# Two reorderings in a hybrid attention step: a later residual split on VectorE, and applying before scoring on TensorE

### Which function is being tuned?

```python
SEQ, D_MODEL, HEAD_DIM, TOPK_MAX = 4096, 1024, 64, 256
H_A = H_B = 8; KVH_A = KVH_B = 2; H_IDX, D_IDX = 4, 64

def project(x, norm_g, w_in, qn_a, kn_a, qn_b, kn_b):
    h = rms_norm(x, norm_g)
    p = h @ w_in
    qa, ka, va, ga, qb, kb, vb, gb, qi, ki, wi = jnp.split(p, SPLIT_POINTS, axis=-1)
    # q and k of both groups are normed per head
    ...

def dsa_attend(q, qi, wi, k_all, v_all, ki_all, t_pos, topk, rel_bias):
    r = jax.nn.relu(jnp.einsum('bqhe,ble->bqhl', qi, ki_all))
    score = jnp.einsum('bqhl,bqh->bql', r, wi)
    score = jnp.where(adm, score, -jnp.inf)
    _, idx = lax.top_k(score, topk)
    kg = k_all[bi, idx]
    vg = v_all[bi, idx]
    s = jnp.einsum('bqhgd,bqkhd->bqhgk', q, kg) * (HEAD_DIM ** -0.5)
    s = jnp.where(valid, s + bias, -jnp.inf)
    w = jax.nn.softmax(s, axis=-1)
    return jnp.einsum('bqhgk,bqkhd->bqhgd', w, vg)

def merge(oa, ga, ob, gb, w_out):
    y = jnp.concatenate([oa * jax.nn.silu(ga), ob * jax.nn.silu(gb)], axis=-1)
    return y @ w_out
# x + merge(...), and the new keys, values and indexer keys, are returned
```

### What does the change do?

In stage one the two splits of a tile are placed at slot 11 of VectorE's table of estimated times instead of at 10.3, so they stand later among the tests. In stage two TensorE applies the step before right after the transposes, and then computes the scores and turns the gates that are placed in this step; before, these came first.

```diff
@@ -1013,7 +1013,7 @@
                             yield us_at(t, slot)
                             sum_heads(t)
                         if slot == 11 and t < TILES:
-                            yield us_at(t, 10.3)
+                            yield us_at(t, slot)
                             split_q(t)
                             split_k(t)
                 yield FAR_AWAY - 1
@@ -1632,14 +1632,14 @@
             for n in range(N_JOBS):
                 for g in range(n_steps(n)):
                     turn(n, g)
+                    if last is not None:
+                        apply(*last)
+                    last = (n, g)
                     for kind, m, j in PLACED[n, g]:
                         if kind == "score":
                             score(m, j)
                         else:
                             turn_gate(m, j)
-                    if last is not None:
-                        apply(*last)
-                    last = (n, g)
             apply(*last)
             turn_gate(TILES - 1, 1)
```

### What did one profiled run look like?

One profiled execution on the slowest core, in us unless ns is written; L12 is line 12 of the kernel. 1 busy time (PEld: TensorE's weight loads), 2 busy tenths in 40 slices (PEclk: granted clock), 3 DMA queues, 4 the chain that ended last, 5 costly groups with the idle time before them and its releaser, 6 DMA issues. The chain is left out here.

```text
span 5149.3 us, 78325 instructions
## 1 busy us (share of the span) xinstructions
PE 4358.7 (85%) x26505; PEld 2723.9 (53%) x26505; DVE 3487.5 (68%) x6644; ACT 3454.5 (67%) x6887; POOL 1618.2 (31%) x1358
## 2 busy tenths in 40 slices
PE   6767777777677786877689999989999999989999
PEld 3434443434333343434366777767777777754444
DVE  1266778888797898989477777786676768625111
ACT  1578888988787797873388888868788885520100
POOL 1345566667657856777310000000000000000000
PEclk9888889888788888888799999999999999999999
DMA  6211111100011111101421111011010010034423
GB/s 142 68 44 44 37 38 36 38 30 34 27 40 40 37 36 41 41 32 44 155 72 61 43 45 44 28 53 39 26 42 25 28 40 24 12 113 138 115 97 102
DMA packets 201975, 276.98 MB, mean 54 GB/s; under 512 B 50496, under 2 KB 134176, under 8 KB 201056
## 3 DMA queue, kind: packets, MB, share of 16 engines
q1 hardware_dynamic: 198624, 271.81, 16.9%
q10 hardware_dynamic: 2960, 0.17, 0.0%
HBM read 156.73 MB, written 114.16 MB: 53 GB/s over the span
## 5 line engine op out<-in xcount | busy, mean ns | idle before, releaser
L595 PE MATMUL bank<-w,x 128*128 128x512 f32 (+1 forms) x2848 | 1248.7, 594 | 23.9 <-DVE w L940 12.9
L1042 DVE TENSOR_SCALAR_CACHE_REDUCE ties<-score,cand 128x512 int8<-128x512 f32 (+13 forms) x448 | 1110.6, 2479 | 123.1 <-POOL score L916 107.8
L595 PEld LDWEIGHTS bank<-w,x 128*128 128x128 f32 x2848 | 573.1, 205 | 607.2 <-issue 541.4
L806 ACT ACTIVATE act_junk<-score,a_cand,a_sign 128x384 int8<-128x384 f32 (+13 forms) x420 | 879.4, 2094 | 14.0
L613 PE MATMUL bank<-kiT,qi 128*128 128x512 f32 (+3 forms) x1136 | 400.4, 495 | 409.6 <-DVE kiT L960 204.2
L1832 DVE CUSTOM_DVE_ANT_0 row<-bank,mask 128x512 f32<-128x512 f32 (+3 forms) x1024 | 622.6, 639 | 180.5 <-PE bank L1571 179.4
L1538 POOL TENSOR_TENSOR near_bias<-table,mask 128x2048 f32<-128x2048 f32 (+1 forms) x32 | 129.5, 4047 | 1789.8 <-DVE part L1832 1773.7
L1766 ACT ACTIVATE pT<-bank 128x512 f32<-128x512 f32 (+2 forms) x704 | 368.3, 523 | 455.6 <-PE bank L1587 453.7
L1668 ACT ACTIVATE row<-row,top 128x1024 f32<-128x1024 f32 (+7 forms) x640 | 632.9, 990 | 4.0 <-DVE top L1845 4.0
L1587 PE MATMUL bank<-ident,row 128*128 128x128 f32 x4224 | 597.3, 282 | 25.3 <-DVE pT L1943 19.5
L1571 PE MATMUL bank<-kT,qb 64*128 64x256 f32 (+1 forms) x4352 | 609.0, 397 | 8.1 <-DVE part L1832 4.7
(11 more groups left out here) (255 smaller groups left out, 4894.9 us busy)
## 6 DMA issues: line engine op xcount, KB each, us to landing
qk_t<-ring SPq DMA_DIRECT2D x66, 256.0 KB, 2.0
gates<-ring SPq DMA_DIRECT2D x66, 256.0 KB, 2.0
gate<-gates SPq DMA_DIRECT2D x33, 512.0 KB, 3.4
out<-x_in SPq DMA_DIRECT2D x33, 512.0 KB, 2.9
x<-in_x_prompt SPq DMA_DIRECT2D x32, 512.0 KB, 3.7
mixed<-mixT SPq DMA_DIRECT2D x64, 256.0 KB, 2.0
mix_in<-mixed SPq DMA_DIRECT2D x32, 512.0 KB, 4.3
x_in<-in_x_prompt SPq DMA_DIRECT2D x32, 512.0 KB, 3.9
```

The source lines that it names most:

```text
L595: ins = pe.matmul(p_bank[n % 2][:, 0:n1 - n0], held[:, c * P:(c + 1) * P], w[:, c, n0:n1], start=(c == 0), stop=(c == KC - 1))
L806: tick(act.activation(junk, row, ACT.Sign, bias=c, scale=back, accum_out=a_sum[:, :]))
L1042: n = tick(dve.tensor_scalar(ties[:, 0:width], row, c.bitcast(F32), 0.0, ALU.is_ge, ALU.add, accum_out=counts[:, i:i + 1]))
```

### How fast was the old version?

| | before |
|---|---|
| median of 3 runs | 5150.95 us (5147.29 to 5151.13) |
| the profiled execution | 5151.13 us, its span 5149.3 us |
| TensorE (PE) busy | 4358.7 us, 85% |
| VectorE (DVE) busy | 3487.5 us, 68% |
| ScalarE (ACT) busy | 3454.5 us, 67% |
| GpSimd (POOL) busy | 1618.2 us, 31% |
| mean granted TensorE clock | 0.918 of full |

### What was predicted before the run?

The prediction took stage one as paced by a ring of waits among VectorE, TensorE and ScalarE, and stage two as bound by TensorE's queue. 5151 + 63 + 7 = 5221 us, range 5150 to 5290.

### Did it help?

New time over old: 1.0083, so slower.

| | before | after |
|---|---|---|
| median | 5150.49 us (5147.29 to 5151.13, 4 runs) | 5193.16 us (5189.86 to 5194.4, 4 runs) |
| ratio | | 1.0083, 95% interval 1.0067 to 1.0099 |
| span of the profiled execution | 5149.3 us | 5189.6 us |

The changed kernel is 42.7 us slower. The places of the loss in the trace are not the ones that the sum had. Stage one ends at the same time: the first scores of stage two start at 2493.7 us, 2492.6 before (so stage one ends at about 2,490 us, and not at 2,300 as said ahead). The first output projection starts at 4622.8 us, 4581.8 before, so stage two grew by 40 us. TensorE's granted clock in stage two was 0.98 in both traces, so the clock did not make the difference.

What follows compares the result with a forecast made beforehand.

Steps and rivals of the forecast that it cites:

- the sum: Whole kernel: 5151 us before, +63 us in stage one and +7 us in stage two, giving 5221 us.
- The step on the second stage: Stage two: TensorE is bound by its own queue, swapping scores and application leaves its sum alone; +7 us.
- The step on the first stage: Stage one: later split lengthens TensorE's 22 waits by 4 us each, less some 25 us partly free; +63 us.
- The way to the other side: Late split fills half VectorE's 75.4 us waits, early application takes half TensorE's 34.6 us: about 5096 us; chance 0.10.

Runs made afterwards that it cites:

- the shorter maximum: Kernel before with the maximum over 64 keys of each row of group A's scores: 5146.89 us scores first, 5153.12 us application first, against 5153.56 us.

### Why the total came out near and both of its terms were wrong

**The main cause.** The kernel became 42.7 us slower because in stage two TensorE applies the probabilities of the step before ahead of the scores. That starts the scores one group (1.02 us) later against the transposes. In the 62 of 704 steps that hold a unit of group A's scores, always with group B's beside it, VectorE has the longest work behind them: 1.23 us to add the bias, 1.22 us for the maximum, two small instructions of 0.17 us, then at least two additions of 0.69 us for group B. Its copy of the next probabilities stands behind all of these. Before, at tile 25, that copy ended about 0.6 us ahead of the transposes that need its bank; after, they were due about 0.4 us before its end, and waited. Over all 62 such places, the time from these transposes to the next step's grew by 39.7 us in the traces; all steps of stage two together grew by 42.1 us. With the new order in these 62 steps alone the kernel took 5192.65 us against 5154.98 us, as much as with the new order everywhere (5193.14 us); with the old order in these 62 steps alone and the new one elsewhere it took 5164.0 us. With the new order everywhere but 0.80 us less VectorE work in the 62 steps it was 6.2 us above its counterpart with the old order, instead of 38.

The Trainium skill, in PSUM — Partial Sum Buffer, section "Engine vs sequencer instructions", says that VectorE's queue is strictly first in, first out. The trace agrees: in that step of tile 25 the copy started at 3968.96 us, straight behind the last addition, though the transposes that it reads had been issued from 3965.62 us and the application behind them had started at 3966.64 us.

**The step on the second stage failed.** It said that TensorE is bound by its own queue there, that the swap leaves its sum alone, and that +7 us is enough. TensorE's instructions are indeed the same (19360 matmuls in stage two of either trace), and 3.11 us stays the usual time of a step with one unit of group B's scores. But the prediction took its rhythm from such a plain step and gave the 1 us of delay no price. The price had to be read from the step with the least room. From the start of group A's scores to the end of VectorE's next copy took 5.96 us (5.27 + 0.69); to the transposes that need its bank 6.58 us before (6.07 + 0.51). Taking 1.02 us out of a room of 0.6 us leaves a deficit of 0.4 us, and there are 62 such steps: an estimate of 25 us from this one place. The measured term is +38.2 us for this part alone (5193.14 against 5154.98 us). The room is not the same everywhere: the time from the late transposes to the next ones grew by 0.53 us at tile 25, by 0.64 us on average, and by up to 2.65 us in the early tiles. TensorE's wait for this copy rose by 34.3 us in the traces, and its wait for ScalarE's copy fell by 10.2 us. The waits as the trace counts them are not the whole loss: at tile 25 it shows 0.31 us of waiting where the step grew by 0.53 us.

**The step on the first stage failed.** It put +63 us on the later split of the indexer's queries and keys: 22 waits of TensorE for the split, grown by 4 us each, less 25 us for the 15 splits at which VectorE waited for ScalarE. With the late split alone the kernel took 5154.84 us against 5154.98 us: nothing. The mistake was to take 0.7 of a slot, 4 us, as a delay of every split. A split can only move past whole tests, and in the trace of that run it passed one or two in 19 tiles and none in the other 13. Of the 22 waits, 9 were at splits at which VectorE had waited for ScalarE as well, and 7 at splits that passed no test. At the 6 others the waits grew by 14 us together. Even that did not last: the 17th split was 13.6 us late (up to 4.6 us of it is seen without the change too) and the last one 2.7 us. VectorE's wait for ScalarE at the split fell from 75.4 us to 38.6 us in the changed kernel, but its waits for the projections and for ScalarE's search results grew by 18 and 11 us, so most of this idle time only changed its place. From 1,500 us on there was little to lose; in the kernel before TensorE waited for the split there, up to 2,480 us, only three times:

```profile
PE bank L613 <- ACT relu L736: 135.8, 62, 12.2
...
PE bank L613 <- DVE kiT L960: 25.9, 3, 15.5
```

Mostly it came to the scores with the split already made, and waited inside them for ScalarE instead. What paces that part, and so gives the delay back, was not isolated by a run; that it is given back is measured.

**The way to the other side.** The case for a faster kernel was that the late split fills VectorE's waits at the split with tests, and that the early application takes half of TensorE's 34.6 us of waits for VectorE's copies. The late split did take about half of VectorE's 75.4 us away, but that shortened nothing. The early application took nothing from the 34.6 us; it doubled them.

**The total.** 5221 us was forecast, 5193.16 us measured, slower as said. The sum came near because of two errors of opposite sign, +63 for 0 and +7 for 38 us. That is luck, and no support for the reasoning.

**Still open.** With the old order put back in the 62 steps, 9 us of loss remained (5164.0 against 5154.98 us). Its trace shows nothing of that behind the 62 steps; it is spread over many other places, and no run tells what makes it. With the shorter maximum 6.2 us remained, at the edge of the noise (0.9988, 0.9978 to 0.9997, for one order and 0.9996, 0.9987 to 1.0006, for the other). There the traces still have most of the growth behind the 62 steps, in the early tiles, where 0.80 us less work is not always enough.

### What carries over to other kernels?

When work is reordered on a saturated in-order engine, its own sum does not price the change. List for each kind of step the distance from producing a tile to the instruction that needs the consumer's next result, and the consumer's work in between. The price is set by the step with the heaviest consumer work, however rare, and not by the plain one that fills the timeline.

When an instruction is moved in a table of estimated times, count in the built order what it really passes. Here 13 of 32 splits passed nothing. Idle times of two engines at the same point of a ring cannot be priced one by one either. If both wait around one instruction, moving it first uses up the idle time of one of them, and a lag counts only if it is still there at the end of the stage.

### What did the runs show that was not expected?

VectorE was busy for 1447 of 2129 us of the second stage in the changed kernel (68%), and still 0.80 us of its work in 62 steps was worth most of the difference between the orders: 38 us apart with the full maximum, 6.2 us with the short one. With the scores first, the same 0.80 us in the same steps was worth 6.7 us (5146.89 against 5153.56 us). A maximum over 128x256 elements took 0.42 us, over 128x1024 1.22 us.
